# Token totals of the layer norms taken with 128 streamed columns instead of one, and a PSUM bank for each total

## The diff under test

Every total now streams 128 columns: `ones[:, :]` in place of `ones[:, 0:1]`, and a column of gain squared broadcast to 128 in place of the pair `last2`. So each total fills a bank of 512 columns (4 token blocks by 128 equal columns) where it filled one column in four of 16, and of each block the first column is read. The three totals at the end of a layer take three banks, each announced by itself: `ps 0` (squares) is complete before the last passes of `ps 1` and `ps 2`, and ScalarE's root waits for `ps 0` alone. What was one matmul with two streamed columns (tile 3 with `last2`) is two matmuls of 128, so `ps` has 24 matmuls in place of 20; `ss` keeps its number.

```diff
@@ psum_plan
-... + [("ps", l), ("r", l), ("rs", ...)]
+... + [("ps", l, n) for n in range(3)] + [("r", l), ("rs", ...)]
@@ token_sums (TensorE)
-                for n, (src, other, at, waits) in enumerate(tiles):
-                    for wait in waits:
-                        pe.wait_ge(*after(*wait))
-                    wide_ = other.shape[-1]
+                for n, (src, wait) in enumerate(tiles):
+                    pe.wait_ge(*after(*wait))
                     for tt in range(NT):
-                        ins = mm(ps[:, 4 * tt + at:4 * tt + at + wide_], src[:, tt * P:(tt + 1) * P], other,
-                                 start=n == 0 and tt == 0, stop=n == len(tiles) - 1 and tt == NT - 1)
+                        ins = token_pass(ps, src, ones[:, :], tt, n == 0 and tt == 0, n == len(tiles) - 1 and tt == NT - 1)
                 ins.then_inc(filled(*job), 1)
+
+            def token_pass(ps, src, other, tt, start, stop):
+                cols_ = slice(tt * P, (tt + 1) * P)
+                return mm(ps[:, cols_], src[:, cols_], other, start=start, stop=stop)
@@ end of a layer of block 1 (TensorE)
-                token_sums(("ps", l), [(sums[:, 0, :], one, 0, [("post_acc", l, KT - 2)]), (sums[:, 1, :], one, 1, []),
-                                       (sums[:, 6, :], one, 2, []), (sums[:, 3, :], last2[:, l, :], 0, [("post_sq", l, KT - 1)]),
-                                       (sums[:, 5, :], one, 2, [("wo_x", l, KT - 1)])])
+                totals = [take("ps", l, n) for n in range(3)]
+                pe.wait_ge(*after("post_acc", l, KT - 2))
+                for n, tile_ in enumerate((0, 1, 6)):
+                    for tt in range(NT):
+                        token_pass(totals[n], sums[:, tile_, :], ones[:, :], tt, tt == 0, False)
+                pe.wait_ge(*after("post_sq", l, KT - 1))
+                for n, other in enumerate((ones[:, :], gain2[:, l, KT - 1:KT].broadcast_to([P, P]))):
+                    for tt in range(NT):
+                        ins = token_pass(totals[n], sums[:, 3, :], other, tt, False, tt == NT - 1)
+                    ins.then_inc(filled("ps", l, n), 1)
+                pe.wait_ge(*after("wo_x", l, KT - 1))
+                for tt in range(NT):
+                    ins = token_pass(totals[2], sums[:, 5, :], ones[:, :], tt, False, tt == NT - 1)
+                ins.then_inc(filled("ps", l, 2), 1)
                 spread(("r", l), r_col, "post_inv", l)
@@ root (ScalarE)
-                act.wait_ge(*full("ps", l))
-                a(r_col, bank("ps", l)[:, 0:16].rearrange("p (t n) -> p t n", n=4)[:, :, 0], ACT.Sqrt, scale=1.0 / D,
-                  bias=EPS6).then_inc(up("post_root", l), 1)
+                act.wait_ge(*full("ps", l, 0))
+                a(r_col, bank("ps", l, 0)[:, :].rearrange("p (t n) -> p t n", n=P)[:, :, 0], ACT.Sqrt, scale=1.0 / D,
+                  bias=EPS6).then_inc(release("ps", l, 0), 1)
+                act.wait_ge(*read("ps", l, 0))
+                act.sem_inc(up("post_root", l), 1)
@@ next norm's total (VectorE)
-                link(v.tensor_tensor(e_col, part[:, :, 1], r_col, ALU.mult))
-                v.scalar_tensor_tensor(e_col, part[:, :, 2], 2.0, e_col, ALU.mult, ALU.add).then_inc(release("ps", l), 1)
-                dve.wait_ge(*read("ps", l))
+                c_part, b_part = (bank("ps", l, n)[:, :].rearrange("p (t n) -> p t n", n=P)[:, :, 0] for n in (1, 2))
+                dve.wait_ge(*full("ps", l, 1))
+                v.tensor_tensor(e_col, c_part, r_col, ALU.mult).then_inc(release("ps", l, 1), 1)
+                dve.wait_ge(*read("ps", l, 1))
+                dve.wait_ge(*full("ps", l, 2))
+                v.scalar_tensor_tensor(e_col, b_part, 2.0, e_col, ALU.mult, ALU.add).then_inc(release("ps", l, 2), 1)
+                dve.wait_ge(*read("ps", l, 2))
```

More of the change, by code:

```diff
@@ L135, in psum_plan @@
         jobs += [("ga", l, j) for j in BEFORE_HEAD_NORM[H]]
-        jobs += [(g, l, j) for g in ("pa", "wo") for j in range(KT)] + [("ps", l), ("r", l), ("rs", f"A{l + 1}" if l + 1 < DEPTH else "B0")]
+        jobs += [(g, l, j) for g in ("pa", "wo") for j in range(KT)] + [("ps", l, n) for n in range(3)] + [("r", l), ("rs", f"A{l + 1}" if l + 1 < DEPTH else "B0")]
     for l in range(DEPTH):
@@ L197, in load_order @@
                  (at["iy", l, 1, 3] + 0.3, "bias", l), (at["os", l, H - 1] + 0.3, "x in", f"A{l}"),
-                 (at["ps", l] + 0.3, "x out", f"A{l}"), (at["mo", l, MH - 1] + 0.4, "x in", f"B{l}")]
+                 (at["ps", l, 2] + 0.3, "x out", f"A{l}"), (at["mo", l, MH - 1] + 0.4, "x in", f"B{l}")]
         if l:
             todo += [(at["os", l - 1, H - 1] + 0.4, "layer", l), (at["wo2", l - 1, KT - 1] + 0.3, "x out", f"B{l - 1}")]
-    todo += [(at["ps", DEPTH - 1] + 0.2, "gate blocks", 0), (at["mo", 0, MH - 1] + 0.3, "gate blocks", 1)]
+    todo += [(at["ps", DEPTH - 1, 2] + 0.2, "gate blocks", 0), (at["mo", 0, MH - 1] + 0.3, "gate blocks", 1)]
     return [what for _, *what in sorted(todo)]
@@ L404, in program @@
         gain2 = cols[:, 16:32].rearrange("p (l k) -> p l k", l=DEPTH)
-        last2 = cols[:, 32:36].rearrange("p (l n) -> p l n", l=DEPTH)
         sums = hs["A0"]
@@ L523, in _ @@
                 elif kind == "gate blocks":
-                    sp.wait_ge(*(full("mo", n - 1, MH - 1) if n else full("ps", DEPTH - 1)))
+                    sp.wait_ge(*(full("mo", n - 1, MH - 1) if n else full("ps", DEPTH - 1, 2)))
                     sp.dma_start(lw[:, :, :, :], t["lru_w"][n]).then_inc(lru_in, 16)
@@ L650, in _ @@
             pe.wait_ge(*after("ones"))
-            token_sums(("ss", "A0"), [(hs["A0"][:, k, :], ones[:, 0:1], 0, [("sq", 0, k)]) for k in range(KT)])
+            token_sums(("ss", "A0"), [(hs["A0"][:, k, :], ("sq", 0, k)) for k in range(KT)])
             pe.wait_ge(*after("onehot"))
@@ L828, in _ @@
                     split_tile("wo", l, j, parts=None if j else f"M{l}")
-                one = ones[:, 0:1]
                 if l == 0:
                     pe.wait_ge(*after("gains"))
-                token_sums(("ps", l), [(sums[:, 0, :], one, 0, [("post_acc", l, KT - 2)]), (sums[:, 1, :], one, 1, []),
-                                       (sums[:, 6, :], one, 2, []), (sums[:, 3, :], last2[:, l, :], 0, [("post_sq", l, KT - 1)]),
-                                       (sums[:, 5, :], one, 2, [("wo_x", l, KT - 1)])])
+                totals = [take("ps", l, n) for n in range(3)]
[12 more added lines that the diff above has]
+                ins.then_inc(filled("ps", l, 2), 1)
                 spread(("r", l), r_col, "post_inv", l)
@@ L842, in _ @@
                 if l:
-                    token_sums(("ss", ph), [(hs[ph][:, 0, :], ones[:, 0:1], 0, [("sq_acc", 0)]),
-                                            (hs[ph][:, KT - 1, :], ones[:, 0:1], 0, [("sq", 1, KT - 1)])])
+                    token_sums(("ss", ph), [(hs[ph][:, 0, :], ("sq_acc", 0)), (hs[ph][:, KT - 1, :], ("sq", 1, KT - 1))])
                     spread(("rs", ph), rs_col, "norm_inv", ph)
@@ L1127, in _ @@
                     split_tile("wo2", l, j, ps=own_half(j))
-            token_sums(("ss", "F"), [(hs["F"][:, 0, :], ones[:, 0:1], 0, [("sq_acc", 1)]),
-                                     (hs["F"][:, KT - 1, :], ones[:, 0:1], 0, [("sq", 2, KT - 1)])])
+            token_sums(("ss", "F"), [(hs["F"][:, 0, :], ("sq_acc", 1)), (hs["F"][:, KT - 1, :], ("sq", 2, KT - 1))])
             spread(("rs", "F"), rs_col, "norm_inv", "F")
@@ L1198, in token_root @@
                 act.wait_ge(*full("ss", ph))
-                a(rs_col, bank("ss", ph)[:, 0:16].rearrange("p (t n) -> p t n", n=4)[:, :, 0], ACT.Sqrt, scale=1.0 / D,
+                a(rs_col, bank("ss", ph)[:, :].rearrange("p (t n) -> p t n", n=P)[:, :, 0], ACT.Sqrt, scale=1.0 / D,
                   bias=EPS6).then_inc(up("norm_root", ph), 1)
@@ L1677, in _ @@
             post_ = colA[:, :, COL_A["post"]:COL_A["post"] + KT]
-            link(v.tensor_tensor(gain2, post_, post_, ALU.mult))
-            link(v.memset(last2[:, :, 0:1], 1.0))
-            v.tensor_copy(last2[:, :, 1:2], gain2[:, :, KT - 1:KT]).then_inc(up("gains"), 1)
+            v.tensor_tensor(gain2, post_, post_, ALU.mult).then_inc(up("gains"), 1)
             def recip():
@@ L1705, in invert_root @@
                 if ph == "A0":
-                    v.tensor_copy(ss_col, bank("ss", ph)[:, 0:16].rearrange("p (t n) -> p t n", n=4)[:, :, 0]).then_inc(release("ss", ph), 1)
+                    v.tensor_copy(ss_col, bank("ss", ph)[:, :].rearrange("p (t n) -> p t n", n=P)[:, :, 0]).then_inc(release("ss", ph), 1)
                 elif ph in SUMMED:
@@ L1958, in _ @@
                 dve.wait_ge(*after("post_inv", l))
-                part = bank("ps", l)[:, 0:16].rearrange("p (t n) -> p t n", n=4)
-                link(v.tensor_tensor(e_col, part[:, :, 1], r_col, ALU.mult))
-                v.scalar_tensor_tensor(e_col, part[:, :, 2], 2.0, e_col, ALU.mult, ALU.add).then_inc(release("ps", l), 1)
```

(3 more changed lines are left out.)

## What the kernel has to compute

```python
def rms_norm(x, gain, eps):
    y = x * lax.rsqrt(jnp.mean(x * x, axis=-1, keepdims=True) + eps)
    return y * gain

# block 1, layer l:   h = rms_norm(x, pre_norm[l]);  ...;  x = x + rms_norm(mixed @ w_out[l], post_norm[l])
# block 2, layer l:   h = rms_norm(x, norm_gain_2[l]); ...; x = x + mixed @ w_out_2[l]
# end:                rms_norm(x, final_norm_2)
```

## The kernel as it stood

| | |
|---|---|
| median of 3 runs | 2236.86 us |
| profiled execution, its time | 2236.85 us |
| span in its profile | 2234.8 us |
| PE busy | 2137.4 us (96%) |
| PEld busy (weight loads, beside PE) | 1593.6 us (71%) |
| DVE busy | 1279.9 us (57%) |
| ACT busy | 893.5 us (40%) |
| POOL busy | 625.4 us (28%) |
| granted TensorE clock, mean | 0.975 |

### One profiled run, no edit

One profiled execution on the slowest core, in us unless ns is written; L12 is line 12 of the kernel. 1 busy time (PEld: TensorE's weight loads), 2 busy tenths in 40 slices (PEclk: granted clock), 3 DMA queues, 4 the chain that ended last, 5 costly groups with the idle time before them and its releaser, 6 DMA issues. The chain is left out here.

```text
span 2234.8 us, 25471 instructions
## 1 busy us (share of the span) xinstructions
PE 2137.4 (96%) x9696; PEld 1593.6 (71%) x9696; DVE 1279.9 (57%) x1988; ACT 893.5 (40%) x1406; POOL 625.4 (28%) x282
## 2 busy tenths in 40 slices
PE   8999999998999999998999999899999999989997
PEld 6777864766677864767777876677877688667776
DVE  4788845456688845456587734435155876244341
ACT  4432254433432255433473233445234633144441
POOL 2233420333323320333342300124433331001252
PEclk9999999997999999998999999999999999999999
DMA  6323321322222321322221012113232210111132
GB/s 221 103 78 104 109 66 57 125 92 85 85 92 101 118 67 48 115 88 104 78 85 57 11 41 83 38 48 108 95 123 75 69 38 20 57 38 48 57 113 85
DMA packets 48185, 180.24 MB, mean 81 GB/s; under 512 B 5728, under 2 KB 6624, under 8 KB 46658
## 3 DMA queue, kind: packets, MB, share of 16 engines
q1 hardware_dynamic: 47938, 178.49, 23.4%
q10 hardware_dynamic: 128, 0.13, 0.0%
HBM read 163.93 MB, written 14.68 MB: 80 GB/s over the span
## 5 line engine op out<-in xcount | busy, mean ns | idle before, releaser
L2383 POOL TENSOR_TENSOR w_lo<-wraw,w_hi 128x1024 fp32r<-128x1024 f32 (+1 forms) x222 | 550.6, 2482 | 1439.7 <-ACT w_hi L1150 1439.7
L1150 ACT ACTIVATE w_hi<-wraw 128x1024 fp32r<-128x1024 f32 (+1 forms) x222 | 233.7, 1053 | 692.3 <-PE bank L599 437.0
L585 PE MATMUL bank<-h_hi,w_hi 128*128 128x512 f32 (+1 forms) x1584 | 412.1, 402 | 1.1 <-ACT h_hi L1174 1.1
L594 PE MATMUL bank<-h_lo,w_hi 128*128 128x512 f32 (+1 forms) x1584 | 395.2, 392 | 0.2
L599 PE MATMUL bank<-h_hi,w_lo 128*128 128x512 f32 x1552 | 383.5, 389 | 0.0
L585 PEld LDWEIGHTS bank<-h_hi,w_hi 128*128 128x128 f32 (+1 forms) x1584 | 294.2, 189 | 95.1 <-issue 33.4
L594 PEld LDWEIGHTS bank<-h_lo,w_hi 128*128 128x128 f32 (+1 forms) x1584 | 298.3, 188 | 66.8 <-DVE h_lo L1688 1.7
L599 PEld LDWEIGHTS bank<-h_hi,w_lo 128*128 128x128 f32 x1552 | 290.1, 187 | 61.8
L702 PE MATMUL bank<-arena,wdir 128*128 128x512 f32 x256 | 114.3, 598 | 0.0
L856 PE MATMUL bank<-arena,wdir 128*128 128x512 f32 x208 | 97.6, 605 | 0.7 <-DMA wdir<-in_w_direct 0.7
L2294 DVE TENSOR_TENSOR bank<-bank,con 128x128 f32<-128x128 f32 x64 | 19.2, 299 | 132.7 <-PE bank L1068 131.6
(11 more groups left out here) (380 smaller groups left out, 3318.3 us busy)
## 6 DMA issues: line engine op xcount, KB each, us to landing
wraw<-in_w_split SPq DMA_DIRECT2D x220, 512.0 KB, 3.3
wdir<-in_w_direct SPq DMA_DIRECT2D x44, 512.0 KB, 3.3
x_park<-arena SPq DMA_DIRECT2D x3, 2048.0 KB, 6.2
arena<-x_park SPq DMA_DIRECT2D x3, 2048.0 KB, 7.9
hg_park<-arena SPq DMA_DIRECT2D x2, 2048.0 KB, 8.8
arena<-hg_park SPq DMA_DIRECT2D x2, 2048.0 KB, 8.1
arena<-bias_rows SPq DMA_DIRECT2D x2, 1792.0 KB, 7.3
arena<-in_xT SPq DMA_DIRECT2D x2, 1024.0 KB, 7.2
```

The costliest lines, as they stand in the source:

```text
L585: mm(ps[0:wd, 0:S], hi[:, k, :].bitcast(F32R), h_hi[:, k, :].bitcast(F32R), start=k == 0 and not begun, stop=False)
L594: ins = mm(ps[0:wd, 0:S], hi[:, k, :].bitcast(F32R), h_lo[:, k, :].bitcast(F32R), start=False, stop=bool(parts) and k == KT - 1)
L1150: a(w_hi[:, n % 2, 0:f].bitcast(F32R), wraw[:, n % 2, 0:f], ACT.Copy).then_inc(hi_done, 1)
L2383: nc.gpsimd.tensor_tensor(w_lo[:, n % 2, 0:f].bitcast(F32R), wraw[:, n % 2, 0:f], w_hi[:, n % 2, 0:f], ALU.subtract).then_inc(lo_done, 1)
```

## On the chip

The edit hardly moved the run time (-0.44%).

The kernel after takes 2228.99 us, the median of 15 runs, against 2238.14 us for the kernel before in 15 runs beside it: 9.15 us less, a ratio of 0.9956 with a 95% interval of 0.9946 to 0.9966.

The account below looks back on a forecast made before the run. At five norms nothing overlaps the totals: VectorE and the projections wait, then VectorE's tiles set the pace. Layer ends 5, start 4.5, other norms 1 make 10.5 us, less 2: 2228.4 us, range 2220 to 2237.

Parts of the forecast that it names:

- A wide pass at full clock costs what a narrow one does, 0.115 us: Totals passes on TensorE: 128 columns estimated to cost the same 0.115 us as one, since weight loads set the pace.
- A layer end's totals make the clock fall; the 128-wide spread behind them brings it back: Layer end before the change: one-column passes drop to the lower level from 514; after the next layer end's spread, full.
- Each of the two layer ends gains 2.5 us, although 8 passes were added: Layer ends: 48 passes take 5.5 us, spread begins 1.8 us earlier, its faster half saves 0.7; twice 2.5 is 5.
- What the higher clock gives the next projections is mostly hidden, because VectorE paces them: Projections behind a layer end: the higher clock's gain mostly hidden, because VectorE sets their pace; no size given.
- The other two norms give 1 us together: The two norms besides the start and layer ends, 16 passes each: 1 us gained together.
- The start ends its totals 4.5 us earlier, with everything waiting behind them: Kernel start, 64 passes in 13.79 us: clock lifts after some 4 us, other 45 take 5.2, totals end 4.5 earlier.
- I take off 2 us for clocks that fall in the waits anyway: Whole kernel: 2 us deducted from the summed 10.5 us gain, for clocks that fall in the waits anyway.
- a clock that falls all the same: Strongest opposite case: 8 added passes per layer end cost 0.21 us each, start gains nothing, 2240 us; slower 0.05.

## Looking back

### Why the prediction was right in its sum and where a step missed

The kernel after takes 2228.99 us beside 2238.14 before, and the main cause is TensorE's clock. One-column passes let it fall, or leave it low, while the engine is never idle; 128-column passes of the same number keep it full. With the change's three banks and early root kept but one column streamed again, the kernel took 2239.43 us beside 2237.93 for the kernel before (ratio 1.0007, 0.9996 to 1.0018): the whole gain was gone, and the granted clock stood at 0.50 in five us in which TensorE and its weight loads were busy throughout. The kernel starts at the lower level, 0.215 us a pass, and 128-column passes raise it. The Trainium skill, page "TensorE: Matmul & The Clock Gate", section "Part 1: The HAM clock gate (the "warmup" mystery)", has it that "the default state is throttled, and activity releases the throttle". The traces agree, with one limit: by the same section of the Trainium skill the gate goes by how busy the engine has been recently, and a busy share of 1.00 with one streamed column did not hold the clock. The measurement decides.

Point by point, each step of the prediction in short:

- "A wide pass at full clock costs what a narrow one does, 0.115 us." Right. In the kernel after 32 wide passes take 3.81 us; less the last one's 0.275 and over 31 that is 0.114 us. In the us from 512 to 513, at full clock in both, the kernel before ran 11 narrow passes and the kernel after 11 wide ones.
- "A layer end's totals make the clock fall; the 128-wide spread behind them brings it back." The fall was read rightly. The return held at the second layer end only: at the first, the kernel before had the lower level until about 534 us, through the same spread and on into the next layer's passes.
- "Each of the two layer ends gains 2.5 us, although 8 passes were added." Right in size: from the first pass to VectorE's first scaling 9.48 us became 6.93 in one and 9.85 became 6.93 in the other. With ScalarE's root made to wait for all totals it was 7.68, so 1.80 of the first 2.55 us come from the width and 0.75 from the root running beside the last passes. The path was partly another. The forecast had the spread begin 1.8 us earlier and its faster first half save 0.7 more; the spread began 1.97 us earlier, but only 0.58 followed from it, because the scaling now waited for VectorE's own small operations for the next norm (the last starts at 515.34 us) and not for the spread, whose first half was over at 515.00.
- "What the higher clock gives the next projections is mostly hidden, because VectorE paces them." Right for the projections themselves: at the first scaling the kernel was 5.51 us ahead, and at the second matmul of the filter network behind them, at 538.72 against 544.28 us, 5.56. Behind that matmul it won more. The eight passes there took 2.94 us (first row, kernel after) against 3.78 (second row, kernel before), and the next passes began 7.22 us ahead:

```profile
539.69 2.94 PE L584 MATMUL bank<-h_hi,w_hi 128*128 128x512 f32 x8
```

```profile
546.08 3.78 PE L585 MATMUL bank<-h_hi,w_hi 128*128 128x512 f32 x8
```

  At the next layer end 7.12 us of it were still there. With one column and the three banks the same eight passes took 2.11 us, so this gain is not tied to the width alone.
- "The other two norms give 1 us together." Right in size, and all of it came from the spread, since the 16 passes themselves took 2.02 us against 1.92. In the profiles the kernel was ahead by 6.27 us at the first totals pass of one and by 6.48 at its first normed tile, and by 7.22 and 8.05 at the last norm: 0.21 and 0.83 us.
- "The start ends its totals 4.5 us earlier, with everything waiting behind them." The totals were right, 4.59 us (13.79 to 9.20). The term for the start was mis-sized: the bias-row matmuls and the spread behind them also run at full clock, and the first norm's tiles begin 6.63 us earlier, not 4.5.
- "I take off 2 us for clocks that fall in the waits anyway." This term was mis-sized too, as far as the profiles tell. In them the five norms sum to 6.63 + 2.55 + 2.92 + 0.21 + 0.83 = 13.1 us, and the spans differ by 8.0: 5.1 us were given back, not 2. By the medians, which differ by 9.15 us with an interval of 7.6 to 12.1, it is 4 us, between 1 and 5.5. The start was 2.1 us too small and the deduction 2 to 3 us too small; that the two misses nearly cancel, and that the forecast of 2228.4 us stands so close to 2228.99, is luck.

Where it is given back can be followed through the two profiles. The lead was 6.63 us at the first tiles, 2.96 at the first layer end's first pass, 5.51 behind that layer end, 7.12 and 10.04 on the two sides of the second, 6.27 and 6.48 around the fourth norm, and 7.22 and 8.05 around the last. So 3.67 us went between the first norm and the first layer end and 3.77 behind the second layer end, while 1.6 us came back between the two layer ends and 0.7 between the fourth norm and the last. The first loss is at the second matmul of the filter network. It began 6.83 us earlier, but behind a wait: the chain through VectorE and ScalarE that feeds it, which slower passes had covered, was not ready. The kernel after there (timeline):

```profile
35.04 1.41 PE L684 MATMUL bank<-arena,mlpw 64*64 64x512 f32 x2 [2.45 <-ACT arena L1248]
36.38 3.30 PE L584 MATMUL bank<-h_hi,w_hi 128*128 128x512 f32 x8
```

The eight passes took 2.11 us before, without the wait. Behind them the lead is 5.30 us (44.82 less 39.52). More went in the same way in places whose instructions and waits did not change. One is near 200 us, where the lead fell from 4.85 to 3.18 us. Timeline and window of the kernel after:

```profile
199.43 4.94 PE L722 MATMUL bank<-arena 128*128 128x512 f32 x7 [2.28 <-ACT arena L1325]
```

```profile
200.00:203.00 3.00, 3.00 (x5) 1.08 (x4) 0.00 (x0) 0.00 (x0) 0.00 (x0) 0.53 0.45 162
```

and of the kernel before, with the same wait of 2.3 us and the clock full behind it:

```profile
204.28 7.13 PE L721 MATMUL bank<-arena 128*128 128x512 f32 x16 [2.29 <-ACT arena L1316]
```

```profile
205.00:208.00 3.00, 3.00 (x8) 1.33 (x8) 0.88 (x2) 0.60 (x1) 0.00 (x0) 1.00 0.41 154
```

Another is in the second block. The timeline of the kernel after has

```profile
1512.58 0.52 PE L1085 MATMUL bank<-con,arena 128*128 128x128 f32 x3 [1.90 <-DVE arena L2317]
...
1515.43 4.61 PE L1092 MATMUL bank<-arena 128*128 128x512 f32 x8 [0.84 <-ACT arena L1625]
```

and that of the kernel before, for the same work behind the same waits,

```profile
1520.56 0.52 PE L1075 MATMUL bank<-con,arena 128*128 128x128 f32 x3 [1.90 <-DVE arena L2305]
...
1522.97 2.39 PE L1082 MATMUL bank<-arena 128*128 128x512 f32 x8 [0.84 <-ACT arena L1614]
```

Eight passes of 4.61 us stand against eight of 2.39, and the lead fell from 7.54 us to 5.12 (1527.04 less 1521.92). But this fall stands in the profiles of the four other kernels measured too, also in that with one-column passes and the three banks, which gained nothing: there, too, the eight passes took 4.61 us. So it is hardly a price of the change; the kernel before escaped it in the one profile kept of it. A layer later the kernel before has this fall too; its window there reads

```profile
2118.00:2124.00 6.00, 5.16 (x11) 2.97 (x12) 0.95 (x2) 4.95 (x5) 0.00 (x0) 0.50 0.00 0
```

So the same short wait is followed by a fall in one profile or layer and by none in another. What decides it was not tried; that it is the moment at which the wait arrives is a guess. With the first norm alone the same was seen: the kernel before, with only its first norm widened, was 6.85 us ahead at the first tiles and 4.1 us faster at the end (2233.86 us, ratio 0.9981, 0.9970 to 0.9992). The fall near 200 us stands in all three profiles whose first norm was wide and in none of the three where it was narrow; whether it must, or only fell so in one profile of each, is open. So is how much of the 4 to 5 us is a price of the change and how much is the luck of the profiles compared.

The way in which the time could have ended on the other side was said to be a clock that falls all the same, with 8 added passes at 0.21 us for each layer end, for 2240 us. With 128 columns it did not happen; the kernel with one column and the new banks shows what it would have cost, and took 2239.43.

### What to carry to other kernels

When a matmul only sums over partitions, look at the passes' pitch and the granted clock, not at the busy share: if weight loads set the pace, more streamed columns are free (one column or 128, a pass took 0.11 us at full clock), and here they kept the clock full through the reduction and what waits behind it. Splitting totals into banks of their own so that the longest chain can start early is worth having only with the clock held, where it gave 0.75 us; at the lower level the added passes ate it, and a layer end took 10.59 us in place of 9.48. And what is won at the start of a chain is partly paid back where the engine now reaches a wait that it used to arrive at late, so count the next wait for another engine before the gain is booked in full.

### What the runs showed of the hardware that was not expected

- The clock fell to the lower level with TensorE and weight loads busy 5.00 of 5.00 us, when each pass streamed one column (512.91 us on, about 2 us into the run of passes). With 128 columns the same passes ran at 1.00 to their end.
- From the low level at the kernel's start, 64 one-column passes in a row (13.79 us) never lifted the clock; in 64 wide ones it rose after about 4 us (some 18 passes), and they took 9.20 us; in the kernel after with ScalarE's root held back, which changes nothing here, it took about 5 us. The record of the granted clock reads 1.00 there in both cases, and only the pace of the passes shows the level.
- The same waits before the same work (2.3 us near 200 us; 1.90, 0.43 and 0.84 us in the second block) were followed by the lower level in one profile and by the full clock in the other: eight passes of 4.61 us against 2.39. Such falls move the whole kernel by some us. Of the 15 runs of the kernel after, the four fastest (2217.30 to 2226.60 us) had a mean granted clock of 0.981 to 0.985 and the other eleven (2227.81 to 2230.65) 0.979. In the kernel before the clock (0.972 to 0.976) does not order the runs so, and that such falls make up its 14 us between the fastest and slowest run (2232.17 to 2246.09) was only argued.
